# Two pairs of score tiles made the first phase of a top-k search

**Profile.** The page is one execution under the profiler, slowest core; times in us unless marked ns, Lnnn a source line. Parts: engine busy times, 40 slices in busy tenths (PEclk is TensorE's granted clock), DMA queues, the critical chain, the costliest instruction groups (busy, mean ns, idle before and its releaser), DMA issues.

```text
span 1376.1 us, 24287 instructions; the slowest of 8 cores (1360.1 to 1376.1 us)
## 1 busy us (share of the span) xinstructions
PE 1096.4 (80%) x6632; PEld 517.2 (38%) x6632; DVE 904.1 (66%) x1423; ACT 815.2 (59%) x1372; POOL 393.6 (29%) x1140
## 2 busy tenths in 40 slices
PE   0798834277776769698989799987879899997999
PEld 0345412133322224243334444443444345443444
DVE  5799827853765779887887699888677951223111
ACT  4666443355765678768878977786887554114110
POOL 0001003542364744535455233344311100110000
PEclk9999966556877879899879899999989999998999
DMA  6969742668697769533344143447622433462431
GB/s 149 248 135 120 90 78 58 106 77 126 99 161 171 155 138 194 129 118 126 122 139 165 66 134 127 141 142 212 213 96 96 153 126 121 149 214 93 152 109 58
DMA packets 56243, 182.58 MB, mean 133 GB/s; under 512 B 10080, under 2 KB 25312, under 8 KB 45536
## 3 DMA queue, kind: packets, MB, share of 16 engines
q1 hardware_dynamic: 45744, 151.15, 35.3%
q0 software_dynamic: 8736, 29.24, 17.6%
q10 hardware_dynamic: 1632, 0.65, 0.2%
HBM read 188.49 MB, written 42.99 MB: 168 GB/s over the span
## 4 chain that ended last, share of the span: by engine, by line
PE 51%; DVE 14%; issue 10%; DMA 8%; ACT 7%; POOL 6%; SPq 3%; DVEq 0%; POOLq 0%; ACTq 0%
PE psall L1620 18%; PE psall L1634 10%; PE psall L1589 8%; PE psall L1600 4%; ACT arena L1672 2%; DMA arena<-qi_scratch 2%; DMA arena<-arena 2%; PE psall L1497 2%; PE psall L1493 2%; PE psall L1511 2%; SPq L1331 2%; DVE arena L1893 2%; DVE arena L1159 1%; DVE arena L1156 1%; DVE arena L1157 1%
## 5 line engine op out<-in xcount | busy, mean ns | idle before, releaser
L1893 DVE TENSOR_SCALAR_CACHE_REDUCE arena<-arena 128x384 uint8<-128x384 f32 (+6 forms) x224 | 313.5, 1407 | 84.9 <-POOL arena L2070 78.2
L1672 ACT ACTIVATE arena<-arena 128x768 uint8<-128x768 f32 (+6 forms) x224 | 303.9, 1357 | 102.3 <-POOL arena L2070 91.8
L1620 PE MATMUL psall<-arena 128*128 128x512 bf16 x1408 | 326.6, 389 | 9.8 <-ACT arena L1748 6.1
L1620 PEld LDWEIGHTS psall<-arena 128*128 128x128 bf16 x1408 | 138.4, 100 | 181.3 <-issue 30.0
L1589 PE MATMUL psall<-arena 128*128 128x512 bf16 x768 | 189.8, 402 | 19.6 <-DVE arena L1954 11.5
L1634 PE MATMUL psall<-arena 128*128 128x512 bf16 x704 | 164.5, 387 | 2.8 <-DVE arena L1989 2.8
L2068 POOL TENSOR_SCALAR arena<-arena 128x2 int32<-128x2 f32 x210 | 59.7, 284 | 279.2 <-ACT arena L1672 141.5
L1589 PEld LDWEIGHTS psall<-arena 128*128 128x128 bf16 x768 | 75.9, 102 | 119.1 <-issue 45.8
L1989 DVE TENSOR_TENSOR arena<-arena,psall 128x512 bf16<-128x512 f32 x88 | 60.3, 686 | 78.3 <-PE psall L1620 63.6
L1689 ACT ACTIVATE arena<-psall 128x512 bf16<-128x512 f32 x136 | 80.9, 595 | 37.3 <-PE psall L1497 36.2
L1634 PEld LDWEIGHTS psall<-arena 128*128 128x128 bf16 x704 | 68.3, 99 | 86.1 <-issue 12.0
(11 more groups left out here) (248 smaller groups left out, 1650.6 us busy)
## 6 DMA issues: line engine op xcount, KB each, us to landing
arena<-wgu_scratch SPq DMA_DIRECT2D x44, 1024.0 KB, 5.6
arena<-wm_scratch SPq DMA_DIRECT2D x32, 768.0 KB, 7.7
arena<-x SPq DMA_DIRECT2D x32, 512.0 KB, 7.3
arena<-wd_scratch SPq DMA_DIRECT2D x16, 1024.0 KB, 5.5
arena<-wo_scratch SPq DMA_DIRECT2D x8, 1024.0 KB, 5.5
y<-arena SPq DMA_DIRECT2D x32, 256.0 KB, 2.2
arena<-wd_scratch SPq DMA_DIRECT2D x8, 768.0 KB, 5.2
wgu_scratch<-w_ffn_gate POOLq DMA_DIRECT2D x5, 1024.0 KB, 15.1
```

What stands on the lines that cost most here:

```text
L1620: i = e.matmul(bank(st), lhsT=w[:, kc, :], rhs=XB[:, kc, :], start=(kc == 0), stop=(kc == 7))
L1672: e.activation(out=jk[:, 0:width(qt)], in_=isc[qt], func=AF.Sign, bias=bias, accum_out=CNT[:, k, 1:2]).then_inc(ca.sem, ca.up((k, j)))
L1893: e.tensor_scalar(out=jk[:, 0:width(qt)], in0=isc[qt], scalar1=thr, scalar2=float(KSEL - width(PAIR[k][1])), op0=ALU.is_ge, op1=ALU.add, a ...
```

**Old kernel.**

| | before |
|---|---|
| time, median of 3 runs | 1374.46 us (1374.26 to 1383.32) |
| time of the profiled execution | 1377.64 us |
| span of its slowest core | 1376.1 us |
| PE / DVE / ACT / POOL busy | 80% / 66% / 59% / 29% |
| chain that ended last | PE 51%, DVE 14%, issue 10%, DMA 8%, ACT 7%, POOL 6% |
| L1893, counts on VectorE (x224) | 313.5 us busy, mean 1407 ns |
| L1672, counts on ScalarE (x224) | 303.9 us busy, mean 1357 ns |

**Computes.**

```python
rel = jax.nn.relu(jnp.einsum('bqhd,bsd->bqhs', qib, kif))
iscore = jnp.einsum('bqhs,bqh->bqs', rel, wib * w_scale)
iscore = jnp.where(visible[None], iscore, -jnp.inf)
_, idx = lax.top_k(iscore, k_sel)                 # k_sel = 256
...
p = jax.nn.softmax(logits, axis=-1)               # over the selected keys
o = jnp.einsum('bhqk,bqkd->bqhd', p, vg)
...
merged = (jax.nn.sigmoid(g_ssm) * (y_ssm @ w_proj_ssm)
          + jax.nn.sigmoid(g_att) * (y_att @ w_proj_attn))
x = x + merged @ w_out
h2 = _rms(x, norm2_g)
x = x + (jax.nn.silu(h2 @ w_ffn_gate) * (h2 @ w_ffn_up)) @ w_ffn_down
```

**Modification.** The first phase holds two pairs, tiles 2 to 5, where there were two phases of one pair each; the five phases become four. The first and third phase now have their scores in the odd region, the second and fourth in the even one, so that pairs 2 to 6 keep their regions. The four tiles of the first phase take 9216 bytes of the odd region, so the buffers of the state-space branch behind them (RHO_AT) lie higher, and one of two front buffers (sqb) moves to another region. The first score tile waits for two events of the front part.

```diff
-PHASES = [[0], [1], [2, 3], [4, 5], [6]]
+PHASES = [[0, 1], [2, 3], [4, 5], [6]]
...
-        ri = R_ODD if pi % 2 else R_EVEN
+        ri = R_EVEN if pi % 2 else R_ODD
...
-    RHO_AT = R_ODD.start + 6656
+    RHO_AT = R_ODD.start + 9216
...
-        sqb = [S2.take([128, 512], F32) for _ in range(2)]
+        sqb = [S.take([128, 512], F32), S2.take([128, 512], F32)]
...
+                    if (qt, c0) == (2, 0):
+                        e.wait_ge(front.m0_in.sem, 128)
+                        e.wait_ge(front.red.sem, front.red.at(15))
```

**After the run.** Slower: a run takes 1.0% more time than it did.

| | before | changed |
|---|---|---|
| time, median of 8 runs each | 1378.02 us | 1394.82 us |
| ratio to before, 95% interval | | 1.0103 (1.0078 to 1.0128) |
| span of the slowest core, profiled | 1376.1 us | 1391.5 us |
| span, median of the 8 cores, profiled | 1372.9 us | 1382.4 us |

What follows compares the result with a forecast made beforehand. From 250 to 500 us no engine is full; the latency of count, update, next count bounds the searches. The second search ending 45 us earlier gives back 0.27 x 45 = 12 us at the end: 1362 us, range 1338 to 1388.

Steps and rivals of the forecast that it cites:

- The second search would start beside the first and end 45 us earlier: From 250 to 500 us: second pair scored and searched beside the first, its latency-bound search ending 45 us earlier.
- TensorE would run denser over 45 us and give back 12 us: After the searches: TensorE busy share 0.92 instead of 0.65 over 45 us, giving back 0.27 x 45 = 12 us.
- The new wait costs nothing: First score tile's wait: copies land by 188 us, before the first count at 230.9 us, so no cost.
- The rest of the chain and the later searches stay: Behind the second search: rest of the chain and later searches with larger tiles unchanged; no time given.
- The way to the slower side: More counts on nearly full VectorE, earlier loads in crowded DMA queues: about 1390 us; slower by over 1% 0.22.
- The load of 29 us that was to strike twice: Score load on the chain in crowded DMA queues, 29 us; one more such would hold in-order TensorE.

**Why the prediction was wrong.**

- **The main cause of the outcome.** Putting two pairs in one phase takes a dependence from the planner (pairs 2 and 3 after the masks of pair 0), and without it the planner settles on other lists for all engines. With that dependence alone put back, everything else changed, the kernel took 1.0000 of the time before (0.9974 to 1.0027), against 1.0103. The new lists end the search of pair 4 by 34 us sooner and start block 1's feed-forward part 16 us later. In the seam between block 1's output projection and that part TensorE idled 14.4 us instead of 7.7 us, and from 500 to 740 us 37.4 us instead of 33.7 us; together these are 10.4 us, where the whole span has 8.8 us more. In a kernel with the new order up to 766 us (in the trace of the kernel before) and the old one behind it, moving the border to 867 us took TensorE's busy time from 740 to 960 us from 195.7 to 186.6 us (core 0); the span is 11.3 us longer in the profile, and 5.5 us over all runs, each taken against the kernel before on the same chip.
- **The second search would start beside the first and end 45 us earlier: this step failed, and the gain hung on it.** Its last count came at 486.4 us instead of 490.9 us, a gain of 4.5 us; with the old lists in the new layout it came at 483.9 us, so even this is no more than two profiles differ. The searches still ran one after the other: the second one's first count started at 293.7 us and the next only at 330.0 us, behind the first search's last at 311.0 us (299.4, 335.2 and 317.4 us before). The phase boundary was not what held the second pair. When the gate on its scoring alone is taken from the planner, 12 of the 3100 places in the lists change and none on VectorE: the planner puts this scoring behind the scan and between the first search's counts anyway. The count of phases was taken for the order of the lists.
- **TensorE would run denser over 45 us and give back 12 us: failed with it.** On the slowest cores it was busy 27.11 us instead of 30.14 us from 450 to 500 us, and 41.97 us instead of 45.88 us from 700 to 750 us. What came sooner was the search and the attention of later pairs. TensorE's total idle time did not shrink, it grew by 8.8 us.
- **The new wait costs nothing: right.** The copies had landed by 161.9 + 18.4 = 180.3 us, and the kernel with that wait and the old order was not slower.
- **The rest of the chain and the later searches stay: wrong, and no term stood for it.** This is the step that made the kernel slower. All lists are made anew when one dependence changes: 2304 of the 3100 places are others. The loss lies in the re-ordered stretches behind the second search: from 500 to 740 us, and in the seam at 770 to 805 us, 300 us behind that search; with the old order up to 515 us and the new one behind it the kernel took 1.0128 of the time before (1.0085 to 1.0171). The planner's own estimate of the end had moved the same way, from 1116.4 to 1121.8 us of its clock, and could have been read from the kernel. It is no sure guide: for the kernel with the new order up to 766 us it says 1112.6 us, sooner than before, and that one took 1.0056.
- **The way to the slower side: its time was near (1390 us), its mechanism was not this.** The load of 29 us that was to strike twice left the chain, two others of 25.07 and 23.14 us took its place, and block 0's merge ended at 463.0 us instead of 462.8 us. No cost of loads in that stretch is seen.
- **The clock.** Over the runs the mean granted clock was 0.890 in the kernel before and 0.883 in the changed one. In the changed kernel the stretch at 250 us has TensorE busy for 27 of 50 us at 0.53 of the full clock, near the lower level of 1.2 GHz, and that from 1150 to 1200 us is busy for all 50 us at 1.00, the upper level of 2.4 GHz. The Trainium skill, "TensorE: Matmul & The Clock Gate", Part 1, says that the throttled state is the default and activity releases it; these stretches agree. It is seen in the seam of block 1 as well: on core 0 of the changed kernel a score matmul of 512 columns takes 0.38 us ahead of the 8.6 us wait and 0.58 us behind it (granted clock 1.00 from 760 to 768 us, 0.51 from 777 to 784 us), and in the kernel before one takes 0.59 us behind the wait of 5.6 us. So a gap costs more than its own length; what part of the 1.03% that is was not measured.
- **What stays open.** The kernel with the new order up to 766 us still took 1.0056 (1.0025 to 1.0088). Its profile shows no more idle time in all (271.1 us), but 3.7 us more from 500 to 740 us, with 4.2 us less up to 500 us than with the old order in the same layout; its mean granted clock was 0.885 over the timed runs, against 0.890. How much either of the two costs was not separated. Nor is it shown which step in the seam of block 1 must stand first: with the mask work moved from between the normalisations the seam was as long (35.4 us) and the ratio 1.0118, and the wait of 8.6 us for the first normalisation was left as it was.

**What to carry to other kernels.**

Where a planner makes the order, a change of one dependence can be a change of all lists (2292 of 3100 places for one here, 12 for another): build the variant that has the new layout with the old order, and the layout and the order are priced apart. Before a boundary between phases is removed, take it from the planner alone and count the places in the lists that change; here the gate on the second search was worth 12 of 3100, so lifting it could not bring the search forward. A search that ends 34 us sooner was worth nothing here, as it did not shorten the idle time of TensorE; watch the idle and busy time of the engine that is busiest in each stretch.

**What the runs showed that was not expected.**

The planner refines its order four times. Stopping after the first pass, with no other edit, cost 1.36% (1.0136, 1.0085 to 1.0187), more than the change under study. Lists of the same instructions, with 1092 to 1101 us of TensorE on the slowest core in all kernels here, thus lie over 1% apart.
